# Gated keys left unnormed, their factors in token rows, and both triangular solves on GpSimd

### Which function is being tuned?

```python
h = rmsnorm(h_res, norm1_g)
fq, fk, fv, f_logit, gq, gk, gv, b_logit, a_logit, gz, gate_logit = split(h @ w_in)
fq, fk = rmsnorm(fq, fox_q_norm_g), rmsnorm(fk, fox_k_norm_g)       # per head of 64
y_a = fox_attention(fq, fk, fv, log_sigmoid(f_logit + bias)) @ w_branch_a
gq, gk, gv = split(silu(causal_dwconv(concat(gq, gk, gv), gdn_conv_w)))
gq, gk = l2norm(gq) * 128 ** -0.5, l2norm(gk)                       # per head of 128
beta, g = sigmoid(b_logit), -exp(a_log) * softplus(a_logit + dt_bias)
# in gated_delta_rule, per head and chunk of tokens
G = cumsum(g)
M = einsum('cd,sd->cs', k * beta, k) * exp(G_c - G_s)               # c > s
u_hat, w = solve(M + I, v * beta), solve(M + I, k * beta * exp(G))
aqk = einsum('cd,sd->cs', q, k) * exp(G_c - G_s)                    # c >= s
U = u_hat - w @ S;  o = (q * exp(G)) @ S + aqk @ U
S = S * exp(G_end) + (k * exp(G_end - G)).T @ U
y_b = (rmsnorm(o, gdn_norm_g) * silu(gz)) @ w_branch_b
h_res = h_res + (gates[0] * y_a + gates[1] * y_b) @ w_out
h_res = h_res + convffn(rmsnorm(h_res, norm2_g))
```

### What was edited?

The gdn keys are no longer scaled by the reciprocal of their norm. The sums of squares come out in token rows (88 tokens on partitions, one column for each chunk and head), and their square root and reciprocal root are multiplied into two rows per token that the recurrence reads (tok), into the decay matrix and into the decay of the core's own queries. The logarithm of beta is added to the decay's rows before they are spread, so that the step head_b is gone and mats multiplies the keys by themselves. The side steps of the heads begin at unit 7 and not behind unit 9; the sums of squares of the fox keys and their norms come later, at unit 13; aqk is now in the window. The order of units is k, fk, fv, v, where it was k, fk, v, fv. GpSimd solves both halves, 6 steps for each unit: half 0 from unit 12, half 1 from unit 17, and stores the results itself. The mask and the attention's queries are prepared before the window ends.

```diff
 KV = ([("k", j) for j in range(HEADS)] + [("fk", b) for b in range(FOX_BLOCKS)]
-      + [("v", j) for j in range(HEADS)] + [("fv", b) for b in range(FOX_BLOCKS)])
+      + [("fv", b) for b in range(FOX_BLOCKS)] + [("v", j) for j in range(HEADS)])
 GDN_OF = {u: (j if what == "k" else HEADS + j) for u, (what, j) in enumerate(KV) if what in "kv"}
-FIRST_FK, FIRST_FV = HEADS, 2 * HEADS + FOX_BLOCKS
-FIRST_V = HEADS + FOX_BLOCKS
+FIRST_FK, FIRST_FV, FIRST_V = HEADS, HEADS + FOX_BLOCKS, HEADS + 2 * FOX_BLOCKS
 
 OWN_UNITS = ([("fq", b) for b in range(FOX_BLOCKS)] + [("gq", j) for j in range(HEADS)]
              + [("z", j) for j in range(HEADS)] + [("ga", j) for j in range(KD)] + [("gb", j) for j in range(KD)])
...
         + [("up", n) for n in range(2 * FF_BLOCKS)] + [("down", n) for n in range(FF_BLOCKS)])
 HALO = 4
 RING = 6
-POOL_SOLVES = 5
-
-LOAD_AT = [(len(KV) - 3, 0), (len(KV) - 4, 1)]
-SOLVE_AT = (len(KV) - 3, 0)
-SOLVE_REST_AT = (len(KV) - 1, 2)
-SOLVES_PER_HEAD = 2
+
+FIRST_SIDE = 7
+HEAD_STEPS = [("head_g", 0)] + [s for m in range(1, HEADS) for s in (("head_g", m), ("mats", m - 1))] + [("mats", HEADS - 1)]
+POOL_SOLVES = 6
+SOLVES_FROM = (FIRST_FV, FIRST_FV + 5)
+LOAD_AT = [(SOLVES_FROM[0] - 1, 2), (SOLVES_FROM[1] - 1, 0)]
+FK_AT = (FIRST_FV + 1, 0)
+MASK_AT = (FIRST_V + 4, 2)
 
 
...
+    side = [("tok", 0)] + HEAD_STEPS + [("aqk", 0)]
+    side.insert(side.index(("mats", HH - 1)) + 1, ("q_norm", 0))
+    side.insert(side.index(("mats", HH)) + 1, ("fq_norm", 0))
+    keys = [("pause", 0)] + [("fk_sum", b) for b in range(0, FOX_BLOCKS, 2)] + [("fk_root", 0)] + [("pause", 0)] * 3
+    keys += [("fk_norm", b) for b in range(FOX_BLOCKS)]
 
...
-            if (u, q) >= (HEADS + 1, 2) and side:
+            if (u, q) == FK_AT:
+                side += keys
+            if (u, q) >= (FIRST_SIDE, 0) and side and not (q == 1 and u < HEADS + 2):
                 side_step()
             if q == 0 and u:
...
+        k_ss, k_rec = (flat(gate[1][:])[0:T, i * NT * HEADS:(i + 1) * NT * HEADS].rearrange("p (t n) -> p t n", n=HEADS)
...
+                if u == HEADS - 1:
+
+                    pool.wait_ge(sem("n1_h"), KD)
+                    pool.wait_ge(sem("selects"), 1)
                     pool.wait_ge(sem("w_lo"), u + 1)
-                    for j in range(1, SOLVE + 1):
-                        if solve_after(j) == u:
-                            solve(pool, nc.gpsimd, 1, j)
-                    if u < len(KV) - 1:
-                        pool.wait_ge(sem("solved1"), POOL_SOLVES * (u - len(KV) + 4))
-
-            pool.wait_ge(SIDE_FREE, len(SIDE_STEPS))
-            pool.wait_ge(sem("solved1"), SOLVE)
+                    nc.gpsimd.memset(v_c[:, LANE_HEADS, :], 0.0).then_inc(sem("lanes_zeroed0"), 1)
+                for half in range(2):
+                    first = (u - SOLVES_FROM[half]) * POOL_SOLVES + 1
+                    if half and u == SOLVES_FROM[1] - 2:
+
+                        pool.wait_ge(SIDE_FREE, SIDE_NO[("fk_root", 0)] + 1)
+                        pool.wait_ge(sem("w_lo"), u + 1)
+                        nc.gpsimd.memset(work[:], 0.0).then_inc(sem("lanes_zeroed1"), 1)
+                        pool.wait_ge(sem("lanes_zeroed1"), 1)
+                    if 1 <= first <= SOLVE:
+                        pool.wait_ge(sem("w_lo"), u + 1)
+                        pool.wait_ge(sem("fq_normed"), 1)
+                        for j in range(first, min(first + POOL_SOLVES, SOLVE + 1)):
+                            solve(pool, nc.gpsimd, half, j)
+                        pool.wait_ge(sem(f"solved{half}"), min(first + POOL_SOLVES - 1, SOLVE))
...
             def k_sum(i):
                 pe.wait_ge(sem("k_sq"), i + 1)
-                if i == 0:
-                    side_use(("k_root", 0))
-                    pe.wait_ge(sem("const_loaded"), 16)
-                last = i == HEADS - 1
-                mm = window_sums(row_of(i), work[:, i % 2, :], pair(SIDE), i == 0, last)
-                mm.then_inc(SIDE_READY if last else sem("k_sum"), 1)
+                side_use(("k_sum", i))
+                for t in range(NT):
+                    mm = nc.tensor.matmul(k_sums[:, t, :], work[:, i % 2, t * T:(t + 1) * T], ones[:, 0:1],
+                                          start=True, stop=True)
+                mm.then_inc(SIDE_READY, 1)
 
             def tok_turn(_):
                 side_use(("tok", 0))
                 pe.wait_ge(sem("stat_rows"), 4)
+                pe.wait_ge(sem("const_loaded"), 16)
                 for t in range(NT):
...
-            def k_norm(i):
-                side_use(("k_norm", i))
-                pe.wait_ge(sem("n_split"), 2)
-                pe.wait_ge(sem("selects"), 1)
...
             def head_g(m):
                 side_use(("head_g", m))
                 pe.wait_ge(sem("g_split"), 2)
-                spread(sel_r[:, m, :], g_hl)
-
-            def head_b(m):
-                side_use(("head_b", m))
-                pe.wait_ge(sem("b_split"), 2)
-                spread(sel_r[:, m, :], b_hl)
+                pe.wait_ge(sem("selects"), 1)
+                spread(sel_r[:, m, :], g_hl, G_HALF)
 
             def mats(m):
                 side_use(("mats", m))
+                pe.wait_ge(sem("woven"), m + 1)
                 for t in range(NT):
                     at = slice(t * T, (t + 1) * T)
                     mm = nc.tensor.matmul(ps[0:T, 6 + t // 3, (t % 3) * T:(t % 3 + 1) * T], k_c[:, m, at],
-                                          work[:, m % 2, at], start=True, stop=True)
+                                          k_c[:, m, at], start=True, stop=True)
                 mm.then_inc(SIDE_READY, 1)
 
             def turn_v(b):
@@ -789,8 +786,7 @@
                 mm.then_inc(SIDE_READY, 1)
 
...
             def load_mask(_):
 
-                act.wait_ge(sem("kv_done"), len(KV))
+                act.wait_ge(sem("q_normed"), 1)
                 act.dma_start(mask_raw, mask).then_inc(sem("mask_loaded"), 16)
 
...
             def gates_b(_):
@@ -1483,6 +1473,11 @@
                 nc.vector.tensor_tensor(to_end[R_G:R_END, :].rearrange("p (t c) -> p t c", c=T),
                                         g_rows[:, :, T - 1:T].broadcast_to([R_END - R_G, NT, T]), g_rows,
                                         ALU.subtract).then_inc(sem("g_rows"), 1)
+                g = st_sum[R_G:R_END, :]
+                dve.wait_ge(sem("g_rows"), 1)
+                nc.vector.tensor_tensor(g_src[:, :, 0:HL], halves(g), halves(st[3][R_F:R_B, :]), ALU.add)
+                nc.vector.tensor_copy(g_src[:, :, G_OWN], halves(g[:, O0:])).then_inc(sem("g_rows"), 1)
+                nc.vector.tensor_copy(g_src[:, :, G_ENDS], halves(g[:, T - 1::T])).then_inc(sem("g_rows"), 1)
...
+            def k_rec_step(i):
+                dve.wait_ge(SIDE_READY, SIDE_NO[("k_sum", i)] + 1)
+                nc.vector.tensor_scalar(k_ss[:, :, i:i + 1], k_sums[:], EPS, None, ALU.add).then_inc(SIDE_FREE, 1)
+                dve.wait_ge(SIDE_FREE, SIDE_NO[("k_sum", i)] + 1)
+                nc.vector.reciprocal(k_rec[:, :, i:i + 1], k_ss[:, :, i:i + 1]).then_inc(sem("k_rec"), 1)
+
...
+            def tok_scale(_):
+
+                dve.wait_ge(sem("k_root"), 1)
+                for row, factor in ((R_B, k_ss), (R_G, k_rec)):
+                    there = tok[:, :, row:row + HEADS]
+                    nc.vector.tensor_tensor(there, there, factor[:], ALU.mult).then_inc(sem("k_root"), 1)
...
-            def k_norm(i):
-                dve.wait_ge(SIDE_READY, SIDE_NO[("k_norm", i)] + 1)
-                nc.vector.tensor_tensor(halves(k_c[:, i, :]), halves(k_c[:, i, :]), pair(SIDE), ALU.mult
-                                        ).then_inc(SIDE_FREE, 1)
-
...
             def head_g(m):
...
-                if m:
-                    dve.wait_ge(sem("decay_own"), m)
-                nc.vector.tensor_tensor(chunks(decay[:]),
-                                        chunks(tok[:, :, m:m + 1].broadcast_to([T, NT, T])),
-                                        tiles_of(pair(SIDE, T), T), ALU.subtract).then_inc(SIDE_FREE, 1)
-
-            def head_b(m):
-                dve.wait_ge(SIDE_READY, SIDE_NO[("head_b", m)] + 1)
-                nc.vector.tensor_tensor(halves(work[:, m % 2, :]), pair(SIDE), halves(k_c[:, m, :]), ALU.mult
+                there = decay[:, m % 2, :, :]
+                nc.vector.tensor_tensor(tiles_of(there[:, :, 0:HL], T), chunks(tok[:, :, m:m + 1].broadcast_to([T, NT, T])),
+                                        tiles_of(spread_pair(T)[:, :, 0:HL], T), ALU.subtract)
+                nc.vector.tensor_tensor(there[:, :, G_OWN],
+                                        tok[:, NT - 1:NT, m:m + 1].broadcast_to([T, 2, OWN // 2]),
+                                        spread_pair(T)[:, :, G_OWN], ALU.subtract).then_inc(SIDE_FREE, 1)
+
+            def mats(m):
+                there = decay[:, m % 2, :, :]
+                rows = tiles_of(there[:, :, 0:HL], T)
```

(85 more changed lines are left out.)

152 lines of the change are left out of this document (65 added, 87 removed).

### Where does the old version spend its time?

The page is one execution under the profiler, slowest core; times in us unless marked ns, Lnnn a source line. Parts: engine busy times, 40 slices in busy tenths (PEclk is TensorE's granted clock), DMA queues, the critical chain, the costliest instruction groups (busy, mean ns, idle before and its releaser), DMA issues.

```text
span 551.3 us, 9983 instructions; the slowest of 8 cores (545.4 to 551.3 us)
## 1 busy us (share of the span) xinstructions
PE 501.0 (91%) x4220; PEld 479.4 (87%) x4220; DVE 316.4 (57%) x549; ACT 174.9 (32%) x293; POOL 112.1 (20%) x108
## 2 busy tenths in 40 slices
PE   0399999999999999998957989899999999999996
PEld 0299999999999999998945778899989979999985
DVE  3854783564265655677978454279941433336892
ACT  4545624342542433442002242111123020014470
POOL 1733131311221312217984002000000000000000
PEclk9999999999999999998967795589999999999998
DMA  8905434636445445353200064300059988797750
GB/s 251 311 3 138 131 115 114 187 88 185 115 117 145 115 103 155 117 148 111 66 7 20 23 199 137 131 23 2 1 169 332 344 323 281 262 308 262 290 217 19
DMA packets 32160, 83.60 MB, mean 152 GB/s; under 512 B 12067, under 2 KB 12067, under 8 KB 32117
## 3 DMA queue, kind: packets, MB, share of 16 engines
q1 hardware_dynamic: 26072, 80.55, 46.2%
q10 hardware_dynamic: 5693, 1.15, 1.2%
q0 software_dynamic: 352, 1.28, 0.8%
HBM read 81.62 MB, written 1.36 MB: 150 GB/s over the span
## 4 chain that ended last, share of the span: by engine, by line
PE 75%; DVE 16%; DMA 3%; ACT 3%; issue 2%; ACTq 0%; SPq 0%; DVEq 0%; POOLq 0%
PE ps L629 20%; PE ps L1045 13%; PE ps L681 8%; PE ps L982 7%; DVE tanh_out L480 3%; DVE conv_out L484 2%; PE ps L913 2%; PE ps L1068 2%; PE ps L1070 2%; PE ps L937 2%; PE ps L886 2%; PE ps L895 2%; PE ps L639 2%; PE ps L948 2%; PE ps L924 2%
## 5 line engine op out<-in xcount | busy, mean ns | idle before, releaser
L588 POOL TENSOR_TENSOR w_lo<-ring,w_hi 128x1024 fp32r<-128x1024 f32 x24 | 58.1, 2420 | 149.5 <-ACT w_hi L1093 149.3
L629 PE MATMUL ps<-h_hi,w_hi 128*128 128x268 f32 (+1 forms) x384 | 83.7, 300 | 1.4 <-POOL w_lo L588 1.4
L629 PE MATMUL ps<-h_hi,w_lo 128*128 128x268 f32 (+1 forms) x384 | 79.8, 290 | 0.0
L629 PE MATMUL ps<-h_lo,w_hi 128*128 128x268 f32 (+1 forms) x384 | 79.7, 289 | 0.0
L681 PE MATMUL ps<-h_own,ring 128*128 128x66 f32 (+1 forms) x576 | 68.1, 272 | 0.0
L681 PEld LDWEIGHTS ps<-h_own,ring 128*128 128x128 f32 x576 | 67.4, 192 | 0.0
L629 PEld LDWEIGHTS ps<-h_hi,w_hi 128*128 128x128 f32 x384 | 61.8, 193 | 2.3 <-POOL w_lo L588 1.5
L629 PEld LDWEIGHTS ps<-h_lo,w_hi 128*128 128x128 f32 x384 | 61.1, 192 | 0.0
L629 PEld LDWEIGHTS ps<-h_hi,w_lo 128*128 128x128 f32 x384 | 61.1, 193 | 0.0
L1531 DVE SCALAR_TENSOR_TENSOR conv_out<-ps,prm,conv_out 128x528 f32<-128x528 f32 x48 | 36.6, 763 | 19.1 <-ACT conv_out L1153 18.0
L1045 PE MATMUL ps<-h_n,late 128*128 128x96 f32 x256 | 28.9, 275 | 0.0
(11 more groups left out here) (294 smaller groups left out, 957.5 us busy)
## 6 DMA issues: line engine op xcount, KB each, us to landing
ring<-in_w_units SPq DMA_DIRECT2D x86, 512.0 KB, 5.4
late<-in_w_units SPq DMA_DIRECT2D x8, 2048.0 KB, 9.6
m_mem<-in_w_units SPq DMA_DIRECT2D x4, 2048.0 KB, 9.1
v_mem<-in_w_units SPq DMA_DIRECT2D x4, 1536.0 KB, 8.8
x_in<-in_x_t SPq DMA_DIRECT2D x4, 528.0 KB, 7.5
x_t_blocks<-tri_solved SPq DMA_DIRECT2D x6, 96.0 KB, 3.5
sel_raw<-in_selects POOLq DMA_DIRECT2D x1, 512.0 KB, 11.1
small_raw<-in_w_small SPq DMA_DIRECT2D x1, 384.0 KB, 11.8
```

Of the source, the lines that this page charges most:

```text
L588: nc.gpsimd.tensor_tensor(w_lo[:, u % 2, :], ring[:, slot, :], w_hi[:, u % 2, :].bitcast(F32), ALU.subtract).then_inc(sem("w_lo"), 1)
L629: mm = nc.tensor.matmul(out[:, half, :], a(s, k), x[:, k, HALO - halo + half * HL:HALO + (half + 1) * HL], start=start and n == 0, stop=st ...
```

### How fast was the old version?

| what | value |
|---|---|
| median of 3 runs | 550.35 us (550.12 to 552.51) |
| the profiled execution, own time | 553.13 us |
| its span on the slowest core | 551.3 us |
| PE busy, whole span | 501.0 us (91%) |
| VectorE (DVE) busy | 316.4 us (57%) |
| GpSimd (POOL) busy | 112.1 us (20%) |
| 60 to 120 us (window): PE, DVE, POOL busy | 60.00, 38.43, 14.88 us |
| 180 to 240 us (window): PE, DVE, POOL busy | 57.99, 33.97, 13.98 us |
| 265 to 280 us (end of window): PE, DVE, POOL busy | 12.84, 14.42, 13.35 us |
| 280 to 310 us (attention): PE, DVE busy, granted clock | 22.49, 20.85 us, 0.62 |
| 310 to 325 us: PE, DVE busy, granted clock | 12.97, 8.44 us, 0.96 |
| 325 to 345 us (merging): PE busy, granted clock | 18.71 us, 0.58 |

### What was predicted before the run?

PE was taken to bound the kernel where the change acts. The terms 5 + 1 + 2.6 + 0.5 + 1.5 made about 10 us, less 1.5 for crowded head steps, giving 542 us, range 535 to 551.

### What happened to the run time?

New time over old: 1.0048, so close to no change.

| what | before | after |
|---|---|---|
| median of 14 runs | 552.49 us | 555.33 us |
| ratio to the kernel before | 1 | 1.0048 (95% interval 1.0033 to 1.0064) |
| the profiled execution, own time | 553.13 us | 553.10 us |
| its span on the slowest core | 551.3 us | 551.0 us |
| first scores of the attention start at | 285.4 us | 295.1 us |

The kernel became slower by half a per cent. The two profiled executions take the same time, but by another road: on the slowest cores the window, which was to become shorter, is 9.7 us longer, and the stretch of the attention is 10.8 us shorter.

What follows compares the result with a forecast made beforehand.

Steps and rivals of the forecast that it cites:

- VectorE's slack: In the window: VectorE has slack beside the busy PE, so what it loses is worth little; only PE's work and waits count.
- the 1.5 us given back for the crowding of the heads: In the window: head steps crowding units 7 to 12 cost 1.5 us, taken off the gain of about 10 us.
- The spreads that go save 5 us of PE: In the window: eight beta and eight norm spreads go, 7.4 us of PE, counted as 5 us because they overlap neighbours.
- the key sums gain nothing: In the window: 32 records of key sums, 8.5 us, are replaced by 96 narrow ones, 9.0 us, so nothing is gained.
- GpSimd's pace: In the window: late low parts make PE wait 1 to 2 us at eight or so units, 555 us; slower in all 0.11.
- its lead will absorb the lag: In the middle units of the window: the low parts' lead absorbs GpSimd's lag, since first and last solve steps are far shorter.
- The attention and the border before it gain about 5 us: Attention and boundary: moved products aqk 1 us, transposed value's wait 2.6, queries' wait 0.5, leftover solve steps off VectorE 1.5.
- 3 us had been counted for that convolution: At the boundary: the last value unit's convolution, about 3 us, replaces PE's 3.5 us wait for the attention's queries.
- The clock may move by several us either way in the attention: In the attention: its clock, 0.62, may move either way by several us; no term in the sum.

### Why was the prediction wrong?

It forecast 542 us, faster by 1.5%; the kernel takes 555.33 us against 552.49, a ratio of 1.0048. **The main cause of the measured outcome: the saved work of PE was more than eaten by new stops of PE in the window, behind single operations of VectorE and late weights from GpSimd, and by the half clock that followed several of the stops.** The first scores of the attention came at 295.1 us instead of 285.4. With the heads begun at unit 9 and the solves two units later, VectorE's three long pieces cut short and the solve steps cut to one column, all at once, the ratio is 0.974 and the attention starts 16.0 us earlier. What the attention and the stretch behind it gave back, 5.3 and 3.7 us on the median core, kept the loss at half a per cent. Two steps of the prediction failed: that VectorE's slack keeps it out of PE's way, and the 1.5 us given back for the crowding of the heads. Point by point:

- *The spreads that go save 5 us of PE, the key sums gain nothing.* Right in the main, if a little high. From 60 us to the attention PE's idle time grew by 6.5 us, from 11.1 (3.7 to 240 us, 3.6 to 280 us, 3.9 to the first scores) to 17.6 (13.8, 3.3 and 0.6). The clock lost about 6 us more, by an estimate (1 less the granted clock, times the stage): 10.2 us from 60 to 240 us, against some 4 in the kernel before, 1.6 from 240 to 280 us and the rest from 280 us to the first scores, where its clock was 0.55. The window grew by only 9.7 us, so PE's work fell by about 3 us, or by about 4 without the products of queries and keys (1.4 us), which had moved in. The key sums take 8.4 us, 8.5 before; the spread of the decay got wider and takes 4.3, where it took 3.5. With all three causes taken away the attention starts at 279.1 us against 285.4 before.
- *VectorE has slack there, so only PE's work and waits count.* This step failed. It took a mean for every place in the stage. VectorE was busy for 38.43 of 60 us from 60 to 120 us, and 45.94 in the changed kernel: there is slack on average. But the side steps share one pair of PSUM banks, so PE can't begin the next before VectorE, strictly in order, has emptied the last. A side step that comes up behind a reciprocal of 3.45 us (at 146.7 us), one of 3.44 (at 195.9, where ScalarE waited for it and the fox values waited for ScalarE) or the seven operations of the queries' convolution (5.1 us from 116.6) stopped PE, for 2.6, 2.8 and 2.1 us. With these three cut short alone the attention started 6.0 us earlier and the kernel took 545.75 us, a ratio of 0.985.
- *1.5 us given back for head steps that crowd units 7 to 12.* The term was mis-sized by a factor of five: with the heads begun at unit 9 again, the solves two units later and nothing left out, the attention started 7.8 us earlier and the ratio was 0.988. So the change with its old starting point is 1.2% faster than the kernel before; the early start, with the earlier solves that hang on it, turned it slower. Which of the two weighs more wasn't tested. At unit 8 the heads meet the queries' convolution, and the new product that scales the decay, which has both inputs in SBUF, met a low part on GpSimd and took 2.40 us.
- *GpSimd's pace is the strongest way to slower, and its lead will absorb the lag.* The pace was read rightly (a step every 1.47 us at the widest, 1.55 foretold), the absorbing only in part: PE waited for low parts for 3.3 us in two stops, and not at eight units. With solve steps of one column alone the attention started 3.6 us earlier (ratio 0.989), far from the 13 us, 542 to 555, that this way to slower had as its price. That its time, 555 us, is the measured one is luck: most of the loss came from VectorE's side.
- *The attention and the border before it gain about 5 us.* Right in direction, too small. PE's stops at the border fell from 6.1 us to 0.6, since two projections of the core's own tokens (3.7 us) ran while the last value unit was convolved; 3 us had been counted for that convolution. From the first scores to the merging it took 28.8 us instead of 39.6 on the slowest cores, but 28.8 instead of 34.1 on the median ones. Core 7 before, with its 39.6 us, is the extreme: its clock was at 0.50 from 300 to 310 us, where that of core 6, with 33.3 us, was at 1.00. Of the 5.3 us of the median core, 2.3 are the products that moved; the leftover solve steps made 0.8, by the kernel before with them left out; about 2 aren't explained. That the clock at the start alone does it is ruled out: with PE held back for 5.3 us, and a clock of 0.50 at the start, the same stretch took 28.0 us. Behind the merging the median core took 3.7 us less than before, which the prediction didn't have and no run explains.
- *The clock may move by several us either way in the attention.* In the attention it rose: from 285 to 326 us it was 0.95 on the slowest core of the changed kernel against 0.76 before. But it fell in the window, which the prediction took to be at full clock throughout. After a stop of 2.50 us that began at 113.7 us it fell to 0.50, before a second one of 2.06 us at 119.8, and it was still at 0.50 from 120 to 125 us. The Trainium skill, "TensorE: Matmul & The Clock Gate", section "What's actually happening", has the same two levels, 1.2 GHz after idling and 2.4 GHz when busy; the trace agrees, with 0.50 and 1.00 of the full clock.

What stays open: about 2 us of the attention and the 3.7 us behind the merging, on the median core; and why one stop of 2.6 us is followed by half clock and another by full clock.

### What carries over to other kernels?

Read slack at the place, not by the stage: where PE and an in-order engine hand one buffer back and forth, ask for the longest single operation that may stand in the queue ahead of the hand-over, and where it stands. Before moving a chain of small steps earlier, list what else the engine that empties the buffer does in those units (here a convolution of seven operations), and split or move the long ones first. Price a new stop of PE with the half clock that may follow it: here 10.1 us more idle time from 60 to 240 us came with 10.2 us of lost clock (1 less the granted clock, times the stage), of which about 8 fell on time in which PE was at work. And when the slowest cores of two kernels are compared, look at the other seven: here they halve one of the differences.

### What did the runs show of the hardware?

- Stops of PE of 2.5 to 2.8 us in the window were followed by half clock in three cases of four on the slowest core: after 2.50 us the clock was 0.74, 0.50 and 0.74 in the three 5 us stretches from 115 us on, after 2.56 us it was 0.66 from 150 to 155 us, and after 2.77 us 0.50 from 200 to 205 us. After the stop of 2.63 us that ended at 265.7 us it was 1.00. The shorter stops of the window, of 1.05 to 1.44 us, left it at 1.00 (1.44 us, ending at 162.7 us, with 1.00 from 160 to 170 us).
- A product on VectorE with both inputs in SBUF, begun while GpSimd made a low part, took three times its usual time, 2.40 us on every one of the eight cores, as the source view of its line shows (ns: least, median, most):

```profile
L1613 DVE TENSOR_TENSOR decay<-decay,gate x8: 679/698/2398, 112.8 to 170.5; 88x528 f32<-88x528 f32 x8
```

  The low part ran from 112.27 to 114.61 us and the product ended 0.57 us behind it. The kernel before has the same: an operation of 128x528 with both inputs in SBUF (line 1578), begun 0.5 us into a low part that ended at 122.36 us, took 2.45 us and also ended 0.57 us behind it. VectorE's convolution steps at line 1525, which read PSUM, never took over 770 ns, beside low parts too, and a reciprocal of 528 columns, with one input, took its usual 3.44 us (at 79.3 us) beside one. The Trainium skill, "GPSIMD Engine Reference", section "1. Specifications", says that GpSimd shares its SBUF interfaces with VectorE and contends with instructions that have two SBUF inputs; the trace agrees, with 2.40 us against 0.70.
- A reciprocal of 528 columns on VectorE takes 3.44 to 3.45 us, whether on 32 partitions or on 128, five times a product of the same width (0.70 us).
